# One half of the output projection kept in SBUF, and the buffers and pieces around it moved

**Profile.** How to read it: one execution, slowest core, us unless ns; L and a number is a source line. 1 busy time by engine, 2 the same in 40 slices (tenths; PEclk the granted TensorE clock), 3 DMA queues, 4 the chain that set the end, 5 groups by cost and what they waited for, 6 DMA issues and landing times.

```text
span 974.2 us, 13809 instructions
## 1 busy us (share of the span) xinstructions
PE 738.4 (76%) x4618; PEld 381.0 (39%) x4618; DVE 591.3 (61%) x1472; ACT 384.4 (39%) x1175; POOL 298.8 (31%) x317
## 2 busy tenths in 40 slices
PE   6999989989897967764856765866865856766664
PEld 4777767577564523311411311412411411211121
DVE  2121453564547788588577767777766766754454
ACT  2141533232235454546644334335334334333344
POOL 3100010203232533343343434333433343333330
PEclk9999999999998976866685755755755855555555
DMA  9932229638999799999999999999999999999993
GB/s 335 305 104 87 87 87 286 253 137 318 394 423 354 284 424 427 425 427 427 424 427 425 428 425 428 425 427 423 428 425 427 426 428 427 425 428 427 426 426 160
DMA packets 67675, 347.44 MB, mean 357 GB/s; under 512 B 8931, under 2 KB 14150, under 8 KB 30726
## 3 DMA queue, kind: packets, MB, share of 16 engines
q0 software_dynamic: 42352, 306.16, 75.5%
q1 hardware_dynamic: 25120, 40.34, 12.3%
q10 hardware_dynamic: 134, 0.08, 0.0%
HBM read 344.03 MB, written 3.54 MB: 357 GB/s over the span
## 4 chain that ended last, share of the span: by engine, by line
DMA 46%; PE 32%; DVE 9%; issue 7%; ACT 6%; ACTq 0%; DVEq 0%; POOL 0%; POOLq 0%
DMA uv<-in_peer_uv,idx 45%; PE ps L676 10%; PE ps L1101 5%; PE ps L1113 2%; DVE uv L2003 2%; PE ps L1025 2%; PE ps L1078 2%; PE ps L668 1%; PE ps L767 1%; ACT acts L1419 1%; ACT wz L1422 1%; ACT h L1457 1%; ACT acts L1411 1%; PE ps L786 1%; ACT L1411 1%
## 5 line engine op out<-in xcount | busy, mean ns | idle before, releaser
L2003 DVE CUSTOM_DVE_ANT_0 uv<-ps,uv 128x1024 f32<-128x1024 f32 x288 | 350.1, 1222 | 197.5 <-DMA uv<-in_peer_uv,idx 172.6
L637 POOL DMA_INDIRECT uv<-in_peer_uv,idx x288 | 276.2, 959 | 468.8 <-PE ps L1101 403.9
L1101 PE MATMUL ps<-uv,wz 128*32 128x256 f32 x2304 | 265.3, 547 | 200.5 <-ACT wz L1422 199.7
L1411 ACT ACTIVATE acts<-dots 128x1 f32<-128x1 f32 x288 | 58.2, 202 | 378.2 <-DVE dots L2003 377.9
L1101 PEld LDWEIGHTS ps<-uv,wz 128*32 128x32 f32 x2304 | 53.8, 129 | 381.1 <-ACT wz L1422 357.9
L676 PE MATMUL ps<-hT,ring 128*128 128x256 f32 (+2 forms) x512 | 123.0, 399 | 0.0
L676 PEld LDWEIGHTS ps<-hT,ring 128*128 128x128 f32 x512 | 96.1, 190 | 22.6 <-issue 1.0
L1422 ACT ACTIVATE wz<-cst,acts 128x32 f32<-128x32 f32 x288 | 92.5, 321 | 9.4
L1419 ACT ACTIVATE acts<-acts,wT 128x1 f32<-128x1 f32 x288 | 84.8, 295 | 9.3
L1078 PE MATMUL ps<-hla,e 128*128 128x512 f32 x160 | 78.2, 580 | 11.0 <-DVE dots L2003 11.0
L1078 PE MATMUL ps<-hlb,e 128*128 128x512 f32 x128 | 74.4, 680 | 0.0
(11 more groups left out here) (340 smaller groups left out, 741.6 us busy)
## 6 DMA issues: line engine op xcount, KB each, us to landing
ring<-in_w_in SPq DMA_DIRECT2D x8, 2048.0 KB, 8.2
uv<-in_peer_uv,idx POOLq DMA_INDIRECT x288, 20.2
ring<-in_w_out SPq DMA_DIRECT2D x2, 2048.0 KB, 8.1
tslot<-in_w_out SPq DMA_DIRECT2D x2, 2048.0 KB, 19.5
tslot<-in_w_branch_a SPq DMA_DIRECT2D x2, 1024.0 KB, 10.6
tslot<-in_w_branch_b SPq DMA_DIRECT2D x1, 2048.0 KB, 17.5
tslot<-in_w_peer_q SPq DMA_DIRECT2D x1, 2048.0 KB, 8.2
ring<-in_w_peer_q SPq DMA_DIRECT2D x1, 2048.0 KB, 10.2
```

The source lines that it names most:

```text
L637: pool.indirect_dma_start(uv[s][:, :], None, peer_uv, bass.IndirectOffsetOnAxis(ap=idx[:, u, at:at + 1], axis=0)).then_inc(uv_landed[s], 16)
L1101: ins = pe.matmul(ps[32 * c:32 * c + 32, bank, c0:c0 + 256], wz[q % NS], uv[s][:, D + 256 * c:D + 256 * c + 256], start=opens, stop=True, ...
L1411: act.activation(acts[:, 0, s:s + 1], dots[:, s:s + 1], ACT.Gelu).then_inc(gelu_done, 1)
L2003: dve.tensor_tensor_reduce(u, rows, u, 1.0, 0.0, ALU.mult, ALU.add, dots[:, s:s + 1]).then_inc(dotted, 1)
```

**Timings so far.**

| what | value |
|---|---|
| time, median of 3 runs | 974.69 us (974.17 to 978.77) |
| the profiled execution | 976.88 us, span 974.2 us |
| TensorE busy | 738.4 us (76%) |
| VectorE busy | 591.3 us (61%) |
| ScalarE busy | 384.4 us (39%) |
| moved by DMA | 347.44 MB, 357 GB/s over the span |
| chain that ended last | DMA 46%, PE 32%, DVE 9%, issue 7%, ACT 6% |

**Reference program.**

```python
m = sigmoid(gate_a) * (ya @ w_branch_a) + sigmoid(gate_b) * (yb @ w_branch_b)
xp = xp + m @ w_out                                    # 1024 x 1024, float32
...
h = rms_norm(xp, g_norm_ffn)
q = (h @ w_q).reshape(tokens, 8, 2, 64)                # product keys
...                                                    # top 16 experts of each of 8 heads: eidx, wts
act = gelu(einsum('thkd,td->thk', u[eidx], h))         # u, v: 16384 x 1024
y = einsum('thkd->td', wts * act * v[eidx])
```

**Patch.** The half `wo1` of the output projection's weights stays in its slot of SBUF after the sample rows have used it, and only `wo0` is loaded a second time, into another slot and at another time. Prompt tiles take the quarters in the order 2, 3, 0, 1, and everything that indexes the quarters follows. The first four gather buffers lie in the two slots of the second gate's weights, whose columns are now taken in natural order. The two halves of each quarter of tile B are put on TensorE after the same step, and are drained by VectorE after other steps, with a semaphore of their own. The wider set of buffers begins at gather 32.

```diff
-SECOND_GATES = (4, 5, 6, 7, 0, 1, 2, 3)
+SECOND_GATES = (0, 1, 2, 3, 4, 5, 6, 7)
...
-         ("wo1", 5, "o2"), ("wq0", 6, "o1"), ("wq1", 0, "woC"), ("wo0b", 2, "gr7"), ("wo1b", 3, "za7")]
+         ("wo1", 5, "o2"), ("wq0", 6, "o1"), ("wq1", 0, "woC"), ("wo0b", 3, "za7")]
...
-EARLY, WIDER = 16, 34
+EARLY, WIDER = 16, 32
...
-    return (8, 9, 0, 1, 2, 3)[(q - EARLY) % 6] if q < WIDER else (4, 5, 6, 7, 8, 9, 0, 1, 2, 3)[(q - WIDER) % NB]
+    return (8, 9, 0, 1, 2, 3)[(q - EARLY) % 6] if q < WIDER else (4, 5, 6, 7, 2, 3, 8, 9, 0, 1)[(q - WIDER) % NB]
...
+QUARTER = (2, 3, 0, 1)
...
-for _i, _b in enumerate((6, 5, 6, 7)):
-    WORK += [(f"wB{_i}", "v", 23 + 2 * _i, (25, 27, 29, 31)[_i], _b)]
+SECOND_PIECES = ((22, 22), (23, 23), (24, 24), (25, 25))
+for _i, (_b, _drain) in enumerate(zip((6, 5, 3, 7), (28, 29, 29, 31))):
+    WORK += [(f"wB{_i}", "b", SECOND_PIECES[_i][1], _drain, _b)]
...
+    if job[:2] == "wB":
+        return SECOND_PIECES[int(job[2])]
...
-        (uv2, uv3), _ = place(t_at[2], ("uv2", [P, 2 * D]), ("uv3", [P, 2 * D]))
-        (hlb, uv4), _ = place(ring_at + 32768, ("hlb", [P, 2, D], F32R), ("uv4", [P, 2 * D]))
-        (uv5, uv6), _ = place(t_at[0], ("uv5", [P, 2 * D]), ("uv6", [P, 2 * D]))
+        (uv2, uv3), _ = place(ring_at + 32768, ("uv2", [P, 2 * D]), ("uv3", [P, 2 * D]))
+        (hlb, uv4), _ = place(t_at[0], ("hlb", [P, 2, D], F32R), ("uv4", [P, 2 * D]))
+        (uv5, uv6), _ = place(t_at[2], ("uv5", [P, 2 * D]), ("uv6", [P, 2 * D]))
...
-        uv = (uv2, uv3, uv0, uv1, uv4, uv5, uv6, uv7, uv8, uv9)
+        uv = (uv0, uv1, uv2, uv3, uv4, uv5, uv6, uv7, uv8, uv9)
...
-        work_drained = {"v": sem("work_drained_v"), "a": sem("work_drained_a")}
+        work_drained = {"v": sem("work_drained_v"), "a": sem("work_drained_a"),
+                        "b": sem("second_tile_drained")}
...
                 if q == 0:
-                    pool.wait_ge(filled, AT["woC"] + 1)
+                    pool.wait_ge(filled, AT["gr3"] + 1)
                 if q == 2:
-                    pool.wait_ge(filled, AT["gr3"] + 1)
+                    pool.wait_ge(filled, AT["gr7"] + 1)
...
-                unit = f"wo{i // 2}b"
+                i = QUARTER[i]
+                unit = ("wo0b", "wo1")[i // 2]
...
+                for job in work_until("b", q):
+                    drain_work(job, q)
                 if q in LOW_AT:
```

More of the change, by code:

```diff
@@ L247 @@
 WORK_AT = {w[0]: i for i, w in enumerate(WORK)}
-WORK_DRAINS = {e: [w[0] for w in WORK if w[1] == e] for e in "va"}
-WORK_ORDINAL = {n: i + 1 for e in "va" for i, n in enumerate(WORK_DRAINS[e])}
+WORK_DRAINS = {e: [w[0] for w in WORK if w[1] == e] for e in "vab"}
+WORK_ORDINAL = {n: i + 1 for e in "vab" for i, n in enumerate(WORK_DRAINS[e])}
 def pieces_of(job, last):
@@ L1034, in first_queries @@
                 work_need(pe, f"tA{part}")
-                for k in (2 * part, 2 * part + 1):
+                k0 = 2 * QUARTER[part]
+                for k in (k0, k0 + 1):
                     for hh in range(2):
                         ins = pe.matmul(bank[:, hh * P:hh * P + P], w[:, k, hh * P:hh * P + P],
-                                        hT[:, k, COL[A]:COL[A] + P], start=(k == 0 and hh == 0), stop=True,
+                                        hT[:, k, COL[A]:COL[A] + P], start=(part == 0 and k == k0 and hh == 0), stop=True,
                                         skip_group_check=True)
@@ L1129, in turn_quarter @@
                 for m in range(2):
-                    c0 = 256 * i + m * P
+                    c0 = 256 * QUARTER[i] + m * P
                     ins = pe.transpose(out[:, m * P:m * P + P], x[:, A, c0:c0 + P], ident)
@@ L1392, in quarter_squares @@
                 work_need(act, f"wA{i}")
-                cols = slice(256 * i, 256 * i + 256)
+                c0 = 256 * QUARTER[i]
+                cols = slice(c0, c0 + 256)
                 act.activation(h2[:, A, cols], x[:, A, cols], ACT.Square, scale=D ** -0.5,
@@ L1433, in keep_work @@
                     for m in range(2):
-                        k = 2 * n + m
+                        k = 2 * QUARTER[n] + m
                         ins = act.activation(hT[:, k, COL[A]:COL[A] + P], bank[:, m * P:m * P + P], ACT.Copy,
@@ L2014, in drain_work @@
                     t = "AB".index(job[1])
-                    part = x[:, t, 256 * n:256 * n + 256]
+                    c0 = 256 * QUARTER[n]
+                    part = x[:, t, c0:c0 + 256]
                     work_release(dve.tensor_tensor(part, part, bank[:, 0:256], ALU.add), job)
```

**Predicted.** The prediction took the one-megabyte expert gathers, at about 425 GB/s from 340 us, to set the end. It summed 5 us from the earlier buffer release and 0.5 us from the reload to 5.5 us: 969.2 us, between 964.5 and 973.5.

**Outcome.** New time over old: 0.9974, so close to no change.

The changed kernel takes 973.9 us (median of 20 runs, 969.9 to 977.9). The kernel before, timed between them, takes 976.24 us (20 runs, 973.35 to 979.04; the 974.69 us shown ahead is the median of its first 3). The ratio is 0.9974, with a 95% interval of 0.9965 to 0.9984: faster by about 2.3 us (0.26%), where 5.5 (0.56%) were forecast. The profiled execution spans 970.9 us, the one of before 974.2.

What follows compares the result with a forecast made beforehand.

Steps and rivals of the forecast that it cites:

- The reload: Half of the output projection, 2 MB, loaded from about 217 us while the DMA had room; leaving it out counted 0.5 us.
- The release: Last quarter of tile B's projection near 317 us frees four buffers; gather 34 goes out near 320, 7 us earlier.
- the size of the hole: Around 309 to 329 us the DMA moved only 232 and 214 GB/s; two gathers already done there taken off, leaving 5 us.
- some of the added work fits there: From 299 to 309 us TensorE was only 7.43 us busy, so part of the doubled half-quarters was to fit.
- The second step that failed: From 340 us to the end gathers run at about 425 GB/s; gathers starting earlier gain time, so 5 us counted.
- The slower ending that was named: Doubled pieces at low clock, 7.5 us a step, four steps ending near 329 us: about 979 us; slower given 0.06.

**Why the prediction was too large.**

**Main cause of what was measured.** The gain, 2.3 us (973.9 against 976.24 us, ratio 0.9974), comes from the packed half-quarters of the output projection of tile B, the second 128 prompt rows, and the earlier release of the four gather buffers behind them. Two of the half-quarters now stand after each of combines 22 to 25 (the matmuls of a step that use up its gathered rows), where one stood after each of combines 22 to 29. With these two put back and the rest of the change kept, the smaller reload with it, the kernel took 975.63 us against 975.73, ratio 0.9998 (0.9987 to 1.0010).

**The base.** The prediction took its 5.5 us from 974.69 us, the median of three runs; twenty runs put the kernel before at 976.24. Of the 4.7 us between the 969.2 forecast and the 973.9 measured, 1.5 are this, and 3.2 are a gain forecast too large. A gain within half a per cent, as it came, had been given a chance of 0.37.

**The reload (right that it is off the path).** The prediction said that the 2 MB left out had been loaded while the DMA engines had room, and added 0.5 us for them. From 215 to 220 us the engines now move 3 GB/s and not 159, and the first combine starts at 230.74 us where it had started at 230.88. The run just named gains 0.1 us by the medians, with an interval that holds 0 and 0.5.

**The release (right in its mechanism).** Six buffers turn until four more are released, and the packing was to release them earlier: gather 32 (the 1 MB of step 32) was to stay near 317.2 us and gather 34 to go out near 320. In the profiled execution they went out at 317.23 and 319.74 us; gather 34 had gone out at 327.18.

**The step that failed: the size of the hole.** The sum took (425 - 214) x 10 / 425 = 5 us from one execution of the kernel before. That execution had a spell of low clock (a stretch in which TensorE's granted clock falls to its lower level) in the very hole: a half-quarter took 3.76 us and not 1.99. The prediction saw it and used it only for the risk of the change. In place of the 5 us the runs showed a lead of 2.0 to 3.6 us. In that execution gather 34 went out 27.4 us after gather 28; in an execution of the kernel before in which matmuls that nobody reads filled TensorE's waits, without such a spell, it was 25.1 us. In the packed order the same distance was 19.7 us without a spell and 21.4 with one. To compare the orders, the transfers still to come are added, so that the count ends when gather 34 has arrived. Then the new order leads by 5.3 us if a record with a spell is set against one without (29.9 and 24.6), which is the forecast. It leads by 3.0 us without a spell on either side (27.6 and 24.6), by 3.6 us with one in each (29.9 and 26.3), where the spells lie at different half-quarters, and by 2.0 us where both have it in the first piece of tile B (28.3, with the old order and the smaller reload, and 26.3). The two kernels with unread matmuls in TensorE's waits were 3.45 us apart in their medians (971.1 and 974.55).

**Why a gather sent 5.4 us earlier is worth only 3.** In the records without a spell, gather 34 goes out 25.1 us after gather 28 in the old order and 19.7 in the new. But the old order has sent gathers 32 and 33 well before then, while the new one sends 32, 33 and 34 within 2.5 us and the queue has all three still to move. The packing also costs something ahead of the release. TensorE was 7.43 of 10 us busy from 299 to 309 us; with the doubled pieces it is 10.00. The prediction's "some of the added work fits there" was too kind: gathers 29 to 32 go out 1.2 to 1.9 us later, counted from gather 28, than in the old order without a spell. With its waits filled, the packed order has little to absorb a spell: where the first pair of half-quarters ran partly at the low clock, it took 5.41 us and not 3.72, and gather 32 came 1.7 us later. In the old order a first half-quarter of 3.40 us made gather 29 1.4 us late, gather 30 0.1 us and gather 34 0.7 us.

**The second step that failed: a microsecond won there need not arrive.** The sum carried the 5 us to the end in full, since the DMA was full from 340 us on. In two of four records of the new order it was not: from 404 to 424 us it moved 367 and 335 GB/s and not 425, and gathers 60 to 70 waited for combines on TensorE, which free the ten buffers (they took 37.5 and 38.2 us, against 30.1 us in nearly the same program at the high clock). That cost these two executions 1.9 and 4.1 us. It is the clock that differs between the slower of them and the one at 30.1 us: from 404 to 424 us it was 0.68 and 0.91. But the low clock alone does not bring the dip: with the old order and the smaller reload it was 0.76 there, as in the changed kernel, and the DMA moved 425 GB/s. And with most of the query product of these steps left out, the changed kernel took 972.8 us, ratio 0.9970, hardly less than without the cut. So the dip explains single slow executions, and a share of the typical one was not shown.

**The slower ending that was named** had the doubled pieces at the low clock in all four steps, at 979 us. In the four records of the packed order it met the first of the four pieces at most, in two of them, for 1.7 us.

What stays open is how often each spell comes. Four records of each order do not give frequencies, so the missing part, from 5 to 2.3 us, is divided only roughly: 1.4 to 3 us of the 5 were never there once like is set against like, and the dip takes some on top in some executions.

After the same wait of 1.46 us ahead of combine 22 the first pair of half-quarters took 3.72 us in one execution and 5.41 us in two others. The Trainium skill, "TensorE: Matmul & The Clock Gate", section "What's actually happening", says that the lower clock is the default and that activity releases it, and that the number of matmuls which run at it differs from run to run of the same kernel. The traces agree with the second; of the first they show that a busy engine can stay at the lower level for a while: TensorE was 9.35 of 10 us busy from 379 to 389 us at a granted clock of 0.50 in one execution with unread matmuls.

**What to carry to other kernels.**

Before a hole is read as so many microseconds, look whether TensorE's granted clock fell inside it, and take its length from several executions. Moving work forward into waits shortens the path to the release, but it spends the slack that would have absorbed the next slow spell. A lead of a saturated DMA queue reaches the end only if the engines that free the buffers keep up in every later stage, so the stretches in which they are nearly the limit belong in the sum.

**What the runs showed of the hardware that was not expected.**

- More work made the kernels faster. With matmuls on TensorE that nobody reads (128x512, two after each of combines 38 to 53 and some in waits), the kernel before went to 0.9983 (0.9973 to 0.9994) and the changed kernel from 0.9974 (0.9965 to 0.9984) to 0.9953 (0.9939 to 0.9967). The mean granted clock of their runs was 0.759 and 0.758, against about 0.748 without.
- They do not hold the clock up for certain: in nearly the same program the granted clock was 1.00 (2.4 GHz) from 379 to 389 us in one execution and 0.50 (1.2 GHz) in another.
- From 450 to 930 us the DMA moved 426 GB/s in all eight records, of both orders, with and without unread matmuls. The Trainium skill, "DMA: Bandwidth & Descriptors", section "Where 436 GB/s comes from", states a ceiling of 435 GB/s for the ports into SBUF; the traces stay just under it, and no run here shows what sets their rate.
